# Recurrence gates of a two-block model as 64-row products, with two sets of gate tiles

**Trace summary.** The page is one execution under the profiler, slowest core; times in us unless marked ns, Lnnn a source line. Parts: engine busy times, 40 slices in busy tenths (PEclk is TensorE's granted clock), DMA queues, the critical chain, the costliest instruction groups (busy, mean ns, idle before and its releaser), DMA issues.

```text
span 3281.0 us, 39441 instructions
## 1 busy us (share of the span) xinstructions
PE 3215.8 (98%) x14862; PEld 2633.0 (80%) x14862; DVE 1905.3 (58%) x3077; ACT 1383.0 (42%) x2304; POOL 399.7 (12%) x621
## 2 busy tenths in 40 slices
PE   6999999999999999999999999999999999999998
PEld 4888888888888878888888888887766788888886
DVE  5573434456334387777544546466687687776443
ACT  4782222244333243333233355556576443333221
POOL 1121100012100200000010200011322200001011
PEclk8999999999999999999999999999999999999999
DMA  5565443356543423333853433354976433236662
GB/s 228 167 214 175 129 138 128 110 176 226 185 152 98 138 100 116 116 109 116 259 179 125 141 137 128 133 161 154 201 119 160 149 122 109 103 122 194 221 188 72
DMA packets 226764, 492.03 MB, mean 150 GB/s; under 512 B 21520, under 2 KB 83600, under 8 KB 225040
## 3 DMA queue, kind: packets, MB, share of 16 engines
q1 hardware_dynamic: 145536, 297.06, 29.0%
q0 software_dynamic: 81040, 192.45, 18.6%
HBM read 352.58 MB, written 136.84 MB: 149 GB/s over the span
## 4 chain that ended last, share of the span: by engine, by line
PE 84%; DVE 7%; DMA 3%; ACT 2%; issue 2%; SPq 0%; POOL 0%; DVEq 0%; ACTq 0%
PE p L300 13%; PE p L302 13%; PE p L301 13%; PE p L2183 12%; PE p L2184 12%; PE p L2185 12%; DMA s_aw<-i_adaT 1%; PE p L3245 1%; PE p L1200 1%; DVE s_pr L3316 1%; PE p L1190 1%; PE p L1191 1%; PE p L3231 1%; DVE s_wl L259 1%; DMA s_ad<-i_ada 1%
## 5 line engine op out<-in xcount | busy, mean ns | idle before, releaser
L300 PE MATMUL p<-s_xh,s_wh 128*128 128x512 f32 x2256 | 896.8, 398 | 6.0 <-DVE s_wl L259 3.0
L302 PE MATMUL p<-s_xh,s_wl 128*128 128x512 f32 x2256 | 880.0, 390 | 0.0
L301 PE MATMUL p<-s_xl,s_wh 128*128 128x512 f32 x2256 | 879.2, 390 | 0.0
L300 PEld LDWEIGHTS p<-s_xh,s_wh 128*128 128x128 f32 x2256 | 423.9, 188 | 97.2 <-issue 8.7
L302 PEld LDWEIGHTS p<-s_xh,s_wl 128*128 128x128 f32 x2256 | 423.8, 188 | 90.0
L301 PEld LDWEIGHTS p<-s_xl,s_wh 128*128 128x128 f32 x2256 | 424.1, 188 | 87.1 <-issue 1.9
L2183 PE MATMUL p<-s_xh,s_wh 128*128 128x512 f32 x1152 | 449.5, 390 | 1.6 <-DVE s_wl L2432 1.4
L2185 PE MATMUL p<-s_xh,s_wl 128*128 128x512 f32 x1152 | 448.3, 389 | 0.0
L2184 PE MATMUL p<-s_xl,s_wh 128*128 128x512 f32 x1152 | 448.2, 389 | 0.0
L259 DVE TENSOR_TENSOR s_wl<-s_ws,s_wh 128x1024 fp32r<-128x1024 f32 x155 | 191.2, 1245 | 222.0 <-ACT s_wh L251 221.7
L2183 PEld LDWEIGHTS p<-s_xh,s_wh 128*128 128x128 f32 x1152 | 216.3, 188 | 48.6 <-issue 3.7
(11 more groups left out here) (394 smaller groups left out, 5094.0 us busy)
## 6 DMA issues: line engine op xcount, KB each, us to landing
d_h<-s_fhl POOLq DMA_DIRECT2D x80, 512.0 KB, 3.1
s_ws<-i_Wf SPq DMA_DIRECT2D x48, 512.0 KB, 4.2
s_qb<-i_Wf SPq DMA_DIRECT2D x40, 512.0 KB, 4.0
s_qb<-i_Wf SPq DMA_DIRECT2D x80, 256.0 KB, 3.0
s_ws<-i_Wf SPq DMA_DIRECT2D x80, 256.0 KB, 2.8
s_aw<-i_adaT SPq DMA_DIRECT2D x32, 512.0 KB, 3.7
s_xh<-d_h POOLq DMA_DIRECT2D x16, 1024.0 KB, 11.6
s_xl<-d_h POOLq DMA_DIRECT2D x16, 1024.0 KB, 14.7
```

The costliest lines, as they stand in the source:

```text
L300: pe.matmul(o, wh, H[:, k, c:c + n], start=(k == 0), stop=False)
L301: pe.matmul(o, wh, L[:, k, c:c + n], start=False, stop=False)
L302: last = pe.matmul(o, wl, H[:, k, c:c + n], start=False, stop=(k == 7))
```

**Timings so far.**

- time, median of 3: 3283.25 us (3282.47 to 3284.14)
- the profiled execution: 3282.26 us
- its span in the profile: 3281.0 us
- TensorE busy: 3215.8 us, 98%
- VectorE busy: 1905.3 us, 58%
- ScalarE busy: 1383.0 us, 42%
- GpSimd busy: 399.7 us, 12%
- chain that ended last: PE 84%, DVE 7%, DMA 3%, ACT 2%, issue 2%
- products of the gates (L2890 to L2892): from 1894.5 to 2266.1 us

**Task.**

```python
def rg_lru(u, lam, wa, ba, wx, bx, reverse):
    bsz, s, c = u.shape
    ub = u.reshape(bsz, s, LRU_HEADS, LRU_BLOCK)          # 16 heads of 64 channels
    r = sigmoid(einsum("bshi,hij->bshj", ub, wa).reshape(bsz, s, c) + ba)
    i = sigmoid(einsum("bshi,hij->bshj", ub, wx).reshape(bsz, s, c) + bx)
    log_a = -RGLRU_C * r * softplus(-lam)
    a = exp(log_a)
    beta = sqrt(maximum(-expm1(2.0 * log_a), 0.0))
    _, h = associative_scan(_linear_combine, (a, beta * (i * u)), axis=1, reverse=reverse)
    return h

uc = centred_depthwise_conv(u, conv_w[l], conv_b[l])
h_fwd = rg_lru(uc, ..., False)
h_bwd = rg_lru(uc, ..., True)
y_a = (h_fwd + h_bwd) * gelu(g_lru)
...
merged = gates[:, :, 0] * y_a + gates[:, :, 1] * y_b      # y_b: banded attention
x = x + merged @ w_out[l]
```

**Change tried.** Each head's gates become products over its own 64 rows: the weight of one head and direction is 64 x 128 (both gates side by side), the two heads lie in the upper and the lower 64 partitions, and their products alternate into two banks. The second head's gates stand in the other order, so that each sigmoid reads and writes 64 partitions, 128 sigmoids for 64. The gate tiles get a second set, used by alternate groups, and the scans write over the drive instead of into tiles of their own. VectorE makes the rounded copy of the convolution, and the low part of a split job straight from PSUM, which ScalarE did by a second copy. The last merged store goes behind the first loads of stage 6, and stage 6 prepares its first weights before it waits for the end of stage 5.

```diff
                 if kind == "split":
                     p.hi, p.lo = split_hi.due(), split_lo.due()
+                    bank_free[p.bank] = [p.lo]
...
             ac.activation(o.bitcast(R), ps, ACT.Copy, scale=p.scale).then_inc(*split_hi.up())
-            for t in p.slot2_free:
-                ACW.wait_ge(*t)
-            ac.activation(TMP[:, p.slot2, 0:p.n], ps, ACT.Copy, scale=p.scale).then_inc(*evA.up())
...
     def low_part(p):
-        y = TMP[:, p.slot2, 0:p.n]
-        DVW.wait_ge(*p.ev)
-        dv.tensor_tensor(y.bitcast(R), y, TMP[:, p.slot, 0:p.n], ALU.subtract).then_inc(*split_lo.up())
+        DVW.wait_ge(*p.hi)
+        for t in p.slot2_free:
+            DVW.wait_ge(*t)
+        dv.scalar_tensor_tensor(out=TMP[:, p.slot2, 0:p.n].bitcast(R), in0=B[p.bank][:, 0:p.n], scalar=p.scale,
+                                in1=TMP[:, p.slot, 0:p.n], op0=ALU.mult, op1=ALU.subtract).then_inc(*split_lo.up())
...
+        R_, I_ = [[RES[:, 6, :], RES[:, 7, :]], [RES[:, 2, :], RES[:, 3, :]]], [[IG[:, 0, :], IG[:, 1, :]], [RES[:, 4, :], RES[:, 5, :]]]
+        HEADS = slice(0, 64), slice(64, 128)
...
         def gates_pe(m, d):
...
-            for w in range(2):
-                for h in range(2):
-                    n = 8 * m + 4 * d + 2 * w + h
-                    b, c = 4 + n % 4, (2 * d + w) * 128
-                    for t in (gate_free[b] if n < 4 else [gate.at(n - 3)]):
+            for h in range(2):
+                c = slice(512 * h, 512 * h + 512)
+                for x in range(2):
+                    for t in (gate_free[4 + 2 * h + x] if m == d == 0 else [gate.at(8 * (2 * m + d - 1) + 4 * h + 4)]):
                         PEW.wait_ge(*t)
-                    o, xh, xl = B[b][:, :], UH[:, h * 512:h * 512 + 512], UL[:, h * 512:h * 512 + 512]
-                    pe.matmul(o, BH[:, c:c + 128], xh, start=True, stop=False)
-                    pe.matmul(o, BH[:, c:c + 128], xl, start=False, stop=False)
-                    pe.matmul(o, BL[:, c:c + 128], xh, start=False, stop=True).then_inc(*g_mm.up())
+                o, w = (B[4 + 2 * h][:, :], B[5 + 2 * h][:, :]), slice(128 * d, 128 * d + 128)
+                for i, (W, U) in enumerate(((BH, UH), (BH, UL), (BL, UH))):
+                    for x, head in enumerate(HEADS):
+                        y = pe.matmul(o[x], W[head, w], U[head, c], start=(i == 0), stop=(i == 2))
+                        if i == 2:
+                            y.then_inc(*g_mm.up())
...
-            elif op[0] == "conv_b":
-                ACW.wait_ge(*conv.at(m + 1))
-                ACW.wait_ge(*g_mm.at(8 * m))
-                ac.activation(UH[:, :], UCs[m % 2], ACT.Copy).then_inc(*u_hi.up())
...
-                ACW.wait_ge(*scan.at(2 * m + d - 1))
-                for w in range(2):
-                    for h in range(2):
-                        n = 8 * m + 4 * d + 2 * w + h
-                        ACW.wait_ge(*g_mm.at(n + 1))
-                        ac.activation((Rg if w == 0 else Ig)[d][:, h * 512:h * 512 + 512], B[4 + n % 4][:, :], ACT.Sigmoid,
-                                      bias=vec("lba" if w == 0 else "lbx", 8 * d + m)).then_inc(*gate.up())
+                ACW.wait_ge(*merged.at(m - 1))
+                ACW.wait_ge(*m_out.at(m - 1))
+                for h in range(2):
+                    ACW.wait_ge(*g_mm.at(8 * m + 4 * d + 2 * h + 2))
+                    for w, gates, bias in ((0, Rg, "lba"), (1, Ig, "lbx")):
+                        for x, head in enumerate(HEADS):
+                            at = HEADS[x ^ w]
+                            ac.activation(gates[d][head, h * 512:h * 512 + 512], B[4 + 2 * h + x][at, :], ACT.Sigmoid,
+                                          bias=vec(bias, 8 * d + m)[at, :]).then_inc(*gate.up())
...
                 dv.tensor_scalar(UC, UC, vec("cb", m), None, ALU.add).then_inc(*conv.up())
+                DVW.wait_ge(*conv.at(m + 1))
+                DVW.wait_ge(*g_mm.at(8 * m))
+                dv.tensor_copy(UH[:, :], UC).then_inc(*u_hi.up())
...
             elif op[0] == "scan":
                 DVW.wait_ge(*drive.at(2 * m + 2))
-                DVW.wait_ge(*m_out.at(m))
-                dv.tensor_tensor_scan(HH, Rg[0], Ig[0], 0.0, ALU.mult, ALU.add).then_inc(*scan.up())
-                DVW.wait_ge(*merged.at(m))
-                dv.tensor_tensor_scan(SQ[:, ::-1], Rg[1][:, ::-1], Ig[1][:, ::-1], 0.0, ALU.mult, ALU.add).then_inc(*scan.up())
+                dv.tensor_tensor_scan(Ig[0], Rg[0], Ig[0], 0.0, ALU.mult, ALU.add).then_inc(*scan.up())
+                dv.tensor_tensor_scan(Ig[1][:, ::-1], Rg[1][:, ::-1], Ig[1][:, ::-1], 0.0, ALU.mult, ALU.add).then_inc(*scan.up())
...
         def late_stores():
             for p in jobs[-2:]:
                 fill_pool(p)
+            store_merged(7)
...
         def act_():
+            weights_act(ahead(jobs[1].i, 1))
             for t in gone:
                 ACW.wait_ge(*t)
...
         def dve_():
+            weights_dve(ahead(jobs[1].i, 1))
             for t in gone:
                 DVW.wait_ge(*t)
```

**After the run.** About level: a run takes 0.15% less time than it did.

The change took the kernel from 3283.09 to 3278.11 us (20 executions each), 5.0 us less: ratio 0.9985, 95% interval 0.9978 to 0.9991. The forecast was 20 us.

The account below looks back on a forecast made before the run. The prediction took TensorE to bound the kernel between 1894 and 2265 us; 20 us from paired products, less 4 for the half layout, plus 4 of bank waits gave 20 us less, 3263 us, with 3253 to 3280 eight times in ten.

Parts of the forecast that it names:

- The products: Gate products on TensorE: alternating between upper and lower 64 rows saves 20 us, less some 4 us for the half layout.
- running two at once: Gate products on TensorE: 192 instructions fall from 43.6 us to 23.3 us in all, 20 us less.
- switching: Gate steps on TensorE: entering and leaving the half layout 16 times may give back some 4 us.
- 1.87 at a time: 64-row gate products: overlap estimated from the attention's half-array product, giving 0.227 / 1.87 = 0.121 us per product.
- The waits for the gate banks: Last gate products, waiting for ScalarE's sigmoid: two sets of places free them from the previous scan, perhaps 4 of 7.2 us go.
- ScalarE and VectorE: ScalarE nets some 22 us more over eight groups, about 40% idle; VectorE gains rounding and a 12.4 us store wait.
- The end of the stage: End of stage 5 and its last merged store: the forecast's sum had no term for it.
- The way to the other side: Gate steps: serial products, sigmoids holding banks and late low parts cost about a microsecond each, 3298 us; slower by over 0.2%: 0.08.

**Why the direction was right and the size four times too large.**

The main cause of the outcome: TensorE did its gate steps 24.4 us faster (54.6 to 30.2 us in sum), even more than forecast, but most of that came back as waits behind them, and 5.0 us reached the end. TensorE stood idle for 5.4 us ahead of big products and 2.3 us ahead of the first scores of the attention, and the attention itself took 8.6 us longer: in it TensorE stood idle for 18.3 us instead of 11.7, and worked 7.7 us at the lower of its two clocks instead of 3.4. Of the shortfall, 4.5 to 5.4 us are due to one line of the change, the last merged store put behind the first loads of the attention: with that store alone put back the kernel took 3273.59 us (ratio to before 0.9967, the change's being 0.9985). With the 64-row products and their sigmoids alone, put into the kernel before, it took 3278.50 us (ratio 0.9982): beside that, the rest of the change, late store included, gave nothing that the times show.

- **The products (forecast 16 us less: 20 for running two at once, less 4 for switching).** Right in mechanism, and the sum nearly right in size: a gate step without a wait falls from 2.77 us to 1.79, some 15.7 us over 16 steps. A part of that is luck, as two terms were off and nearly cancel. A pair of 64-row products takes the 0.23 us of one whole-array product, so that running two at once gives 21.8 us (half of 192 distances of 0.227) for the 20 that were estimated from 1.87 at a time. Switching costs 0.40 us a step, some 6.4 us in all, for an estimate of 4. The Trainium skill gives "Up to 2×" for a contraction of at most 64 rows (TensorEngine Tiling (Array Packing), Overview, Theoretical Speedup); the distances of the pairs agree.
- **The waits for the gate banks (forecast 4 us less, by the second set of gate tiles).** Too small, and the wrong reason. Before, the last steps of groups 6 and 7 took 9.9 us more than a step without a wait: 7.2 us of waiting, and most of the rest products at TensorE's lower clock, which was granted from 2259.1 to 2266.0 us, from within the wait of 5.6 us on. After, they took 0.3 us more each. But with the low parts given back to ScalarE, and the second set kept, these waits were back (12.1 us) and the time was 3285.91 us, 7.8 us above the change. What removed them was the second copy taken off ScalarE: with it back, ScalarE stood idle for 15.5 us ahead of these copies, until stores of earlier low parts had landed, and came late to the gate banks.
- **ScalarE and VectorE (forecast: their added work costs nothing, ScalarE being 40% idle).** This failed. The sigmoids went from 2.43 to 5.62 us a step, since one over 64 partitions takes as long as one over 128 (683 ns for 690), and eight follow each other at 0.70 us where the four did at 0.58. The mean load stayed bearable, but in the split jobs near the end ScalarE is late with the rounded weights and copies. VectorE's low part, which now frees the bank, comes behind, and TensorE stood idle for 5.4 us in three gaps ahead of big products. Twice VectorE had waited 8.72 us for ScalarE's rounded weights just before it made such a low part. Putting the low part ahead of the weights' part in VectorE's order left 6.5 us of such gaps, so the order alone isn't the cause. The trace points to ScalarE's lateness; no run took that away by itself. The wait for the low part's store, which VectorE took over, shrank: 3.7 us there, for 12.4 on ScalarE.
- **The end of the stage (forecast: no term).** This is the step that cost most. The sum treated each microsecond that TensorE gains before 2265 us as one that reaches the end; the runs showed the 2.3 and 8.6 us above in its place. The merged data were ready at 2285.1 us, the store was issued at 2299.25 and took 10.1 us to land, and the padding of the keys (2309.67) and the third key load (2309.86) waited for the landing. Put back, the store was issued at 2286.13, landed in 3.1 us, and the key load went out at 2299.68. The change's diff showed this store, and it was left unpriced.
- **The way to the other side (3298 us: products one after another, a microsecond of wait at each gate step).** It did not come; the products run side by side, and no step takes over 2.1 us. One part of it, the doubled sigmoids that hold the gate banks, came wherever the low parts stayed with ScalarE: 12.7 us of waits with the 64-row products alone in the kernel before.

What stays open: with the store back, the attention still takes 221.4 us for 215.7. TensorE's records say where: it stands idle for 16.8 us in it for 11.7, and works 4.1 us at the lower clock for 3.4. Why its operands come later is less sure. The attention begins about 17 us sooner, and the rows of its loads are slower there. Issued from 2305 to 2330 us in the kernel before (KB each, median us to landing):

```profile
s_k<-d_k2l POOLq DMA_DIRECT2D x4, 256.0 KB, 9.7
s_vt<-d_v POOLq DMA_DIRECT2D x1, 1024.0 KB, 14.7
s_qs<-d_q2h POOLq DMA_DIRECT2D x4, 128.0 KB, 8.1
s_qs<-d_q2l POOLq DMA_DIRECT2D x4, 128.0 KB, 9.0
```

and issued from 2288 to 2315 us in the kernel with the store put back:

```profile
s_k<-d_k2l POOLq DMA_DIRECT2D x4, 256.0 KB, 12.7
s_vt<-d_v POOLq DMA_DIRECT2D x1, 1024.0 KB, 20.7
s_qs<-d_q2h POOLq DMA_DIRECT2D x4, 128.0 KB, 10.0
s_qs<-d_q2l POOLq DMA_DIRECT2D x4, 128.0 KB, 11.8
```

There one group of scores, at 2327.53 us, waits 5.3 us for its queries; the kernel before waited 1.2 us for queries in all. That slower loads are the whole rest is read from the traces, not isolated by a run. Nor was the second set of gate tiles tried by itself together with the moved low parts.

**What to carry to other kernels.**

Time saved on the bounding engine is worth what the next stage can take up: ask which loads and stores open that stage, and what each of them waits for, before summing to the end. A store that others wait for belongs where its data are ready, not behind loads that happen to be next in the same queue. And when work is cut into half-height pieces for TensorE, price the pieces on the engine that empties the banks by instruction length, not by partitions (here 683 ns over 64 partitions for 690 over 128).

**What the runs showed that was not expected.**

- TensorE runs upper and lower 64-row products side by side even when the program lists three of one half and then three of the other: gate steps of 30.4 us for 30.2, with pairs that start 10 ns apart (3 ns when listed in turn). The fourth product of the list started ahead of the second.
- Entering and leaving the half layout costs 0.40 us a step, where the estimate had 0.25.
- A wait can cost TensorE more than its length: with 2.3 and 3.0 us of idle time at the start of the attention its granted clock fell to 0.50 from 2312.4 to 2319.2 us, and the big products there started 0.43 us apart for 0.227.
- Giving ScalarE's second copies (0.69 us each, 20 of them) back cost 7 to 8 us in a kernel where ScalarE is busy 43% of the time: a mean share says little of a stretch in which one engine's lateness holds another's banks.
